# A hybrid decoder step: another layout for one gain, more filler products at the front, and another order of transfers and weight splits in the tail

### Which function is being tuned?

```python
a = rmsnorm(h, g_mix);  h += mixer(a)              # w_in, w_branch, w_out
y = moe(rmsnorm(h, g_ffn))                         # top 4 of 32 experts: w_up, SwiGLU, w_down
h += y
gate = sigmoid(rmsnorm(h, g_ple) @ w_ple_gate)     # 1024 x 1024
h += gate * (p @ w_ple)
out = rmsnorm(h, g_final)                          # 512 prompt rows and 32 sample rows
```

### What was edited?

The gain of the first norm is read from an array with its row repeated 128 times, instead of one row read by all partitions. At the start 8 instead of 10 products of `blank` run, the hold before the first projection grows from 26 to 40 transposes, and a hold of 8 is put ahead of the first expert. In the tail SyncE issues the bias rows (bd3) and the gain gple ahead of the last four down chunks, then one gate chunk; the other two gate chunks are issued between the loads of the rows (hq), behind the last scatter; the final gains come after those. Only one gate chunk is rounded and split ahead of the last block's result; the two others stand around the first tile's n_high and n_low. VectorE waits for the final gains ahead of the first output rows.

```diff
@@ -462,7 +462,7 @@
                 src = A["x_prompt"][0, P * i:P * i + P] if i < 4 else A["x_sample"].rearrange("n t d -> (n t) d")
                 sp.dma_start(xin[0:ROWS[i], i, :], src).then_inc(x_in[i], 16)
                 if i == 0:
-                    sp.dma_start(gmix[:], A["g_mix"].broadcast_to([P, D])).then_inc(g_in, 16)
+                    sp.dma_start(gmix[:], A["g_mix_rows"]).then_inc(g_in, 16)
                     sp.dma_start(ident[:], A["c_ident"]).then_inc(g_in, 16)
                 if i == 2:
                     sp.dma_start(raw[0][:], A["w_mix"][0]).then_inc(landed[0], 16)
@@ -607,17 +607,22 @@
             e_prev = sp.value_load(tabE[0:1, bass.ds(nb - 1, 1)], min_val=0, max_val=NEXP - 1)
 
 
-            for l in range(DNC):
-                sp.wait_ge(tiles_done, TB + 12 * nb - 16 + l + 1)
-                sp.dma_start(raw[l][:], w_dn[bass.ds(e_prev, 1), l].rearrange("e p n -> (e p) n")).then_inc(landed[l], 16)
-
-            for g in (2, 3, 4):
-                sp.wait_ge(tiles_done, TB + 12 * nb - 16 + g + 3)
-                sp.dma_start(gate_r[g - 1][:], A["w_ple_chunks"][g]).then_inc(landed[g + 2], 16)
             sp.wait_ge(xh_done, nb)
             for g in range(3):
                 sp.dma_start(bd3[NEXP * g:NEXP * g + NEXP].bitcast(F32), bs_dram[:, g % 2, 2 * FF:]).then_inc(bd_in, 16)
             sp.dma_start(gple[:], A["g_ple"].broadcast_to([P, D])).then_inc(gf_in, 16)
+            for l in range(DNC):
+                sp.wait_ge(tiles_done, TB + 12 * nb - 16 + l + 1)
+                sp.dma_start(raw[l][:], w_dn[bass.ds(e_prev, 1), l].rearrange("e p n -> (e p) n")).then_inc(landed[l], 16)
+            sp.wait_ge(tiles_done, TB + 12 * nb - 11)
+            sp.dma_start(gate_r[1][:], A["w_ple_chunks"][2]).then_inc(landed[4], 16)
+            sp.wait_ge(scattered, 16 * nb - 16)
+            for i in range(NT - 1):
+                sp.dma_start(hq[i][:], h_dram[P * i:P * i + P]).then_inc(x_in[i], 16)
+                if i < 2:
+                    sp.dma_start(gate_r[i + 2][:], A["w_ple_chunks"][i + 3]).then_inc(landed[i + 5], 16)
+            for j in range(4):
+                sp.dma_start(hq[4][TS * j:TS * j + TS], h_dram[SEQ:T, QD * j:QD * j + QD]).then_inc(x_in[4], 16)
             g_final = A["g_final"].rearrange("(a d) -> a d", a=1)
             sp.wait_ge(gsum_done, 1)
             sp.dma_start(gfin[:], g_final.broadcast_to([P, D])).then_inc(gf4_in, 16)
@@ -625,11 +630,6 @@
                 cols = slice(QD * j, QD * j + QD)
                 sp.dma_start(gpl4[TS * j:TS * j + TS], A["g_ple"][:, cols].broadcast_to([TS, QD])).then_inc(gf4_in, 16)
                 sp.dma_start(gfi4[TS * j:TS * j + TS], g_final[:, cols].broadcast_to([TS, QD])).then_inc(gf4_in, 16)
-            sp.wait_ge(scattered, 16 * nb - 16)
-            for i in range(NT - 1):
-                sp.dma_start(hq[i][:], h_dram[P * i:P * i + P]).then_inc(x_in[i], 16)
-            for j in range(4):
-                sp.dma_start(hq[4][TS * j:TS * j + TS], h_dram[SEQ:T, QD * j:QD * j + QD]).then_inc(x_in[4], 16)
             for i in range(NT - 1):
                 dst = O["y_prompt"][0, P * i:P * i + P]
                 for hf in range(2):
@@ -1026,8 +1026,7 @@
             act.wait_ge(pick_in, 1)
             act.wait_ge(gs_tr, 1)
             nc.scalar.activation(gT3[:], slot2(3)[0:3 * NEXP, 0:T], ACT.Copy).then_inc(gs_ev, 1)
-            for g in (2, 3, 4):
-                round_ple(g)
+            round_ple(2)
             act.wait_ge(tiles_done, TB + 12 * nb)
             nc.scalar.activation(yh[0:CAP, 0:2 * LB].rearrange("p (b n) -> p b n", b=2), ps[0:CAP, 0:2, 0:LB], ACT.Copy,
                                  scale=gate1[0:CAP, 0:1]).then_inc(yh_done, 1)
@@ -1085,7 +1084,9 @@
                                          slot2(2)[:, 0:KT * TS].rearrange("p (b j t) -> p b j t", b=2, t=TS), ACT.Copy).then_inc(nhi, 1)
 
 
+            round_ple(3)
             n_high(0)
+            round_ple(4)
             in_square(0)
             in_std(0)
             in_square(1)
@@ -1659,8 +1660,7 @@
             turn_act(acT2, nb - 1)
             dve.wait_ge(scattered, 16 * nb - 32)
             side_rows(nb - 2, TB + 12 * nb - 4)
-            for g in (2, 3, 4):
-                split_ple(g)
+            split_ple(2)
             dve.wait_ge(tiles_done, TB + 12 * nb)
             for g in range(SETS):
                 ins = nc.vector.tensor_scalar(yn[32 * g:32 * g + 32, :], ps[CAP:P, g, 0:LB], gate3[CAP:P, g:g + 1], None, ALU.mult)
@@ -1721,10 +1721,11 @@
             dve.wait_ge(gf_in, 16)
             h_rows(0)
             n_low(0)
+            split_ple(3)
             h_rows(1)
             in_rinv(0)
+            split_ple(4)
             n_low(1)
-            dve.wait_ge(gf4_in, 16 * 9)
             h_rows(2)
             in_rinv(1)
             in_rinv(2)
@@ -1736,6 +1737,8 @@
 
             def out_rows(i):
 
+                if i == 0:
+                    dve.wait_ge(gf4_in, 16 * 9)
                 dve.wait_ge(std_out, i + 1)
                 nc.vector.reciprocal(rinvt[:, 1, i:i + 1], stdt[:, 1, i:i + 1]).then_inc(rinv_out, 1)
                 dve.wait_ge(rinv_out, i + 1)
@@ -1785,7 +1788,7 @@
 
             pe.wait_ge(zero_done, 2)
             blank = qbd[:].rearrange("p n x -> p (n x)")
-            for _ in range(10):
+            for _ in range(8):
                 mmul(ps[:, 7, 0:256], blank[:, 0:P], blank, start=True, stop=True)
             pe.wait_ge(g_in, 32)
             def x_turn(i):
@@ -1810,7 +1813,7 @@
 
             for i in range(3):
                 x_turn(i)
-            hold(26, ps[:, 7, 0:P])
+            hold(40, ps[:, 7, 0:P])
             pe.wait_ge(split_done, 1)
             pe.wait_ge(tl_done, 3)
             first_half(0, 0)
@@ -2228,6 +2231,7 @@
             pe.wait_ge(pp_ev, 4)
             pe.wait_ge(tab_done, 1)
             pe.wait_ge(row1_step, 2)
+            hold(8, ps[:, 3, 0:P])
             for k in range(UPC):
                 pe.wait_ge(landed[k], 16 * used[k] + 16)
                 if k == 0:
@@ -2418,6 +2422,7 @@
     arrays["w_ple_chunks"] = np.ascontiguousarray(np.stack(ple))
     arrays["w_down_rows"] = np.ascontiguousarray(
         a["w_down"][0].reshape(NEXP, DNC, 2, P, D).transpose(0, 1, 3, 2, 4).reshape(NEXP, DNC, P, CH))
+    arrays["g_mix_rows"] = np.ascontiguousarray(np.tile(a["g_mix"], (P, 1)))
     arrays["g_ffn_cols"] = np.ascontiguousarray(a["g_ffn"][0].reshape(KT, P).T)
     arrays["conv_cols"] = np.ascontiguousarray(a["conv_w"][0].reshape(3, CT, P).transpose(2, 0, 1))
     arrays["sink_rows"] = np.ascontiguousarray(np.tile(np.repeat(a["sinks"][0], TDEC), 4)[:, None])
```

More of the change, by code:

```diff
@@ L2398 @@
         "x_prompt", "x_sample", "state_conv", "cache_k", "cache_v", "p_prompt", "p_sample", "sinks", "g_ffn",
-        "g_mix", "g_ple", "w_router", "b_router", "w_up", "b_up", "b_down", "g_final")}
+        "g_ple", "w_router", "b_router", "w_up", "b_up", "b_down", "g_final")}
     w_in, w_br, w_out = a["w_in"][0], a["w_branch"][0], a["w_out"][0]
```

### What does the profiler show before the change?

The page is one execution under the profiler, slowest core; times in us unless marked ns, Lnnn a source line. Parts: engine busy times, 40 slices in busy tenths (PEclk is TensorE's granted clock), DMA queues, the critical chain, the costliest instruction groups (busy, mean ns, idle before and its releaser), DMA issues.

```text
span 1556.6 us, 38297 instructions
## 1 busy us (share of the span) xinstructions
PE 1500.9 (96%) x16286; PEld 848.6 (55%) x16286; DVE 713.2 (46%) x1601; ACT 242.9 (16%) x443; POOL 96.0 (6%) x128
## 2 busy tenths in 40 slices
PE   8999999999999999999999999999999999999788
PEld 7999999998443334433443333343333343333387
DVE  5367333444454345543445433444433344545354
ACT  5433322232100000000000000000000000001244
POOL 0000000000000000110010100001010001010000
PEclk9999999999999999999999999999999999999989
DMA  8411222353989999999999999999999999999801
GB/s 261 152 59 51 83 82 84 137 202 119 388 345 393 393 402 406 394 397 395 400 396 387 399 384 392 396 394 395 383 392 382 391 394 398 386 393 400 304 28 45
DMA packets 80394, 474.10 MB, mean 305 GB/s; under 512 B 13694, under 2 KB 18406, under 8 KB 27236
## 3 DMA queue, kind: packets, MB, share of 16 engines
q1 hardware_dynamic: 73188, 455.68, 74.4%
q0 software_dynamic: 7056, 17.56, 4.7%
q10 hardware_dynamic: 96, 0.07, 0.0%
HBM read 460.62 MB, written 20.88 MB: 309 GB/s over the span
## 4 chain that ended last, share of the span: by engine, by line
PE 56%; DMA 35%; SPq 3%; DVE 3%; ACT 1%; issue 1%; DVEq 0%; ACTq 0%
DMA raw<-w_up 32%; PE ps L2186 21%; PE ps L1837 10%; PE ps L2196 9%; PE ps L2027 3%; SPq L598 3%; PE ps L1777 3%; PE ps L1778 2%; PE ps L1779 2%; DMA raw<-w_ple_chunks 2%; PE ps L2183 1%; PE ps L1901 1%; ACT S L797 1%; DVE S L1184 1%; PE ps L2044 0%
## 5 line engine op out<-in xcount | busy, mean ns | idle before, releaser
L2186 PE MATMUL ps<-raw,xT 128*32 128x512 f32 x6072 | 671.1, 595 | 21.8 <-DMA raw<-w_up 21.5
L2186 PEld LDWEIGHTS ps<-raw,xT 128*32 128x32 f32 x6072 | 189.0, 110 | 486.8 <-issue 383.4
L2196 PE MATMUL ps<-raw,acT 128*32 128x256 f32 x6144 | 337.6, 379 | 0.2 <-DMA raw<-w_down_rows 0.2
L2196 PEld LDWEIGHTS ps<-raw,acT 128*32 128x32 f32 x6144 | 200.5, 110 | 144.4 <-issue 17.7
L1574 DVE TENSOR_SCALAR gl<-ps 128x256 f32<-128x256 f32 x96 | 34.8, 418 | 479.7 <-ACT gl L970 479.7
L1607 DVE STREAM_TRANSPOSE acT<-arow 32x192 f32<-32x192 f32 x512 | 189.3, 370 | 7.4
L1598 DVE STREAM_TRANSPOSE xT<-xg 32x256 f32<-32x256 f32 x372 | 161.9, 435 | 15.4 <-DMA xg<-m_rows,ius 9.7
L970 ACT ACTIVATE gl<-ps 128x256 f32<-128x256 f32 x96 | 29.9, 385 | 691.6 <-PE ps L2186 691.6
L1837 PE MATMUL ps<-aTh,wh 128*128 128x272 f32 x512 | 107.4, 291 | 0.0
L1837 PE MATMUL ps<-aTh,wl 128*128 128x272 f32 x512 | 106.0, 289 | 0.0
L1837 PE MATMUL ps<-aTl,wh 128*128 128x272 f32 x512 | 105.6, 288 | 0.0
(11 more groups left out here) (378 smaller groups left out, 1259.9 us busy)
## 6 DMA issues: line engine op xcount, KB each, us to landing
raw<-w_up SPq DMA_DIRECT2D x253, 1024.0 KB, 27.0
raw<-w_down_rows SPq DMA_DIRECT2D x128, 1024.0 KB, 29.1
raw<-w_mix SPq DMA_DIRECT2D x25, 1024.0 KB, 4.9
raw<-w_ple_chunks SPq DMA_DIRECT2D x4, 1024.0 KB, 30.7
ahead<-w_up SPq DMA_DIRECT2D x3, 1024.0 KB, 15.6
xin<-x_prompt SPq DMA_DIRECT2D x4, 512.0 KB, 6.8
hrow<-x_prompt SPq DMA_DIRECT2D x1, 2048.0 KB, 7.8
h_rows<-hrow SPq DMA_DIRECT2D x4, 512.0 KB, 2.6
```

The source lines that it names most:

```text
L2186: ins = mmul(ps[32 * j:32 * j + 32, b, :], xT[:, k, 32 * g:32 * g + 32], w[:, 512 * q:512 * q + 512], start=False, stop=(k == UPC - 1))
L2196: ins = mmul(ps[32 * j:32 * j + 32, bank + b, 0:LB], a, raw[slot][:, D * (k % 2) + LB * q:D * (k % 2) + LB * q + LB], start=(k == 0), stop ...
```

### How long did it take before?

| | before |
|---|---|
| time, median of 3 (lowest to highest) | 1559.43 us (1556.39 to 1560.81) |
| profiled execution: its own time | 1558.41 us |
| profiled execution: span | 1556.6 us |
| PE busy, share of the span | 1500.9 us, 96% |
| DVE busy | 713.2 us, 46% |
| ACT busy | 242.9 us, 16% |
| DMA, mean over the span | 305 GB/s |

### What did the forecast say?

Two joints between stages were taken to bound the kernel where the change acts. Tail 4.5 us net, front clock 1.6 and norm layout 0.5 summed to 6.6 us, so 1552.8 us, range 1548.5 to 1556.5.

### What happened to the run time?

Change in run time: -0.33%.

The change took 1553.47 us (1552.03 to 1554.99, 8 runs) against 1558.69 us before (1555.1 to 1560.81, 8 runs): a ratio of 0.9967, 95% interval 0.9957 to 0.9977, or 5.2 us less. The profiled execution took 1554.48 us of its own, with a span of 1552.6 us, 4.0 us under the span before.

The account below looks back on a forecast made before the run.

Parts of the forecast that it names:

- the 2.1 us of the front: Before the first projection: filler transposes and half-speed work given back, 1.6 us, plus the norm weights' layout, 0.5 us.
- The queues: Tail: with one gate round and split ahead of yh instead of three, yl starts near 1475, about 6 us gained.
- The price of bias and gain ahead of the down weights: Tail: 0.9 MB issued first delays the down projection and gate transfer by up to 2 us; 4.5 us net remains.
- TensorE is busy behind this, so it carries through: Behind the first projection: TensorE has no idle time, so the front's saving reaches the kernel's end.
- The fourteen more transposes ahead of the first projection: Front: they fill 1.6 us of TensorE's 2.24 us gap; full clock on 3.3 us of half-speed work gives back 1.6 us.
- The norm weights' layout, +0.5 us: Front: reading the repeated norm gain may relieve the first transfers and add 0.5 us of gain.
- The way to the other side: Tail: late gate chunks hold gates, ScalarE and VectorE some 12 us, ending near 1565 us; slower given 0.05.
- The eight transposes ahead of the experts: Ahead of the first expert: filler transposes, the one change of order between front and tail, priced at nothing.

### Why was the prediction right in sum and wrong at the front?

The forecast was 1552.8 us; 1553.47 us came. That they lie so close is in part luck: the forecast took 6.6 us from the median of three runs before (1559.43 us), and 5.2 us came, from the median of eight (1558.69 us). Of the sum, the tail came about as forecast (4.5 us forecast, 4.2 us by the medians of the kernels with and without the new tail), the 2.1 us of the front did not. The main cause of the 5.2 us gained is the tail: the result of the last expert block no longer stands in the queues of ScalarE and VectorE behind gate weights that have yet to land. The copy to yh went from 1477.37 to 1473.27 us and yl from 1481.35 to 1477.25. The changed front without the tail took 1557.69 us (0.9999 of before); with the tail as well, 1553.47 us.

- **The queues, right.** Foreseen was that one round and one split, instead of three of each, would stand ahead of yh, for 4.5 us net; 4.1 us were measured at yh and yl, of which 0.7 us come from the earlier end of the expert loop. From the last up product to the first addition to the rows it was 33.5 us instead of 36.9, and from there to the end the length stayed (73.6 us, before 73.5), so an earlier yl was an earlier end. Neither half gave this by itself. With the new order on the two engines alone the kernel took 1555.17 us, and VectorE waited 5.33 us for the rows, which landed behind the gate chunks (the intervals of this kernel and of the full change overlap; the tails in the traces are 36.3 and 33.5 us). With the new order of transfers alone it took 1562.85 us, since the three rounds then wait for chunks that are issued later.
- **The price of bias and gain ahead of the down weights, mis-sized on TensorE.** The prediction allowed up to 2 us, from 0.9 MB at the stream's rate. TensorE's waits for those weights grew by 3.5 us, and its last down projection ended 3.35 us later. The gate chunk, which ends the wait in the tail, landed 2.2 us later by the clock and 2.9 us later counted from the last up product (25.9 instead of 23.1 us), so on the path that counts the bound was passed as well. With bias and gain issued behind, the waits fell to 0.5 us, the gate chunk came 2.1 us earlier after the last up product, and the kernel took 1549.96 us.
- **"TensorE is busy behind this, so it carries through": the step that failed.** Of 2.1 us for the front, the front alone kept nothing that the times can resolve. The fourteen more transposes ahead of the first projection did what was forecast of them: in every trace with them the clock was 1.00 from 19 to 22 us, where it was 0.50. But TensorE was not the only limit behind them, and the runs show two others. First, the expert biases' chain (their landing, GpSimd's addition, ScalarE's rounding bhi, the store of their parts, then ScalarE's copy ksT and the next weight round) made TensorE wait 0.7 us at 35.4 us and 1.0 us at 49.5 us. With the biases loaded earlier these waits vanished, the experts started 1.6 us earlier, and the kernel took 1556.68 us. Second, the experts' weights: TensorE already waited 21.5 us for w_up before the change, nearly all of it from 800 us on, where the DMA share is 1.00 to 1.01. As far as the transfers set the pace there, what is saved ahead comes out only if they start earlier too; how much of the front's gain was lost so was not separated. In the eight traces the time from the experts' first product to the end of their last up product was 1040.2 to 1043.0 us, a spread wider than the front's gain. In the profiled execution of the full change the chain happened to be early, and the experts started 1.5 us ahead of before; why the biases landed earlier there stays open.
- **The norm weights' layout, +0.5 us: no gain was seen.** It was not tried by itself. In the full change the first tile was ready 0.9 us earlier, but the second still waited for its own transfer (ScalarE began it at 8.42 us, before at 8.45). TensorE then idled 2.5 us instead of 1.7 between the two, the granted clock was 0.61 in the next 3 us, and the first projection started 0.7 us later. That the earlier first tile brought the fall is argued, not tested: with the front alone TensorE idled 3.0 us there and the clock stayed at 1.00.
- **The way to the other side** was gate chunks that land too late and hold the gates. With both orders changed no engine waited for the last two chunks: their rounds began at 1477.57 and 1484.04 us, straight behind other work. With the transfers alone it was this that cost most of the 4.4 us lost: the last round began at 1479.28 us, as its chunk landed, and yl came 3.7 us later than before.

The eight transposes ahead of the experts, priced at nothing, were not tried by themselves. In all seven traces with them the up products start at full speed; in the full change the first 72 took 7.93 us instead of 9.63. But in six of the seven TensorE then waited 1.7 to 2.2 us for the next chunk of w_up, where it waited 0.4 us before. Only in the trace with the new order of transfers alone, where the experts started latest (405.2 us), was there no such wait. So what these transposes saved was mostly waited away again, which the forecast did not foresee.

### What carries over to other kernels?

When an engine's queue holds work whose input is still in flight ahead of work whose input is ready, the queue order is the delay; move the late work behind, and then move the transfers so that what the ready work needs lands first. Either move alone can give little, or cost: the two were worth 2.5 us and -5.2 us apart and 4.2 us together on the same front. A saving ahead of a busy engine carries through only if no second chain ends just behind it and the engine does not itself wait for a stream of transfers later, so look at which engines were idle there, and for what.

### What did the runs show of the hardware?

TensorE waited for down chunks (1.4 us until 1459.81, 0.9 us until 1468.69) while the DMA engines were busy for about half of the time or less. Stretches of the full change (the last three columns are clock, DMA share and GB/s):

```profile
1450.00:1455.00 5.00, 4.04 (x80) 2.18 (x72) 4.17 (x12) 0.00 (x0) 0.00 (x0) 1.00 0.68 252
1455.00:1460.00 5.00, 3.62 (x61) 2.02 (x57) 1.47 (x3) 1.41 (x2) 0.18 (x1) 1.00 0.54 220
1460.00:1465.00 5.00, 5.00 (x96) 3.00 (x92) 0.00 (x0) 0.00 (x0) 1.42 (x1) 1.00 0.53 144
1465.00:1470.00 5.00, 4.10 (x76) 2.25 (x72) 0.00 (x0) 0.00 (x0) 0.00 (x0) 1.00 0.18 45
```

The last chunk landed at 1468.69, in a stretch with a share of 0.18, so the wait was not for the bandwidth of the engines together. The Trainium skill, "DMA: Bandwidth & Descriptors" (section "Why a DMA increments its semaphore by 16 and not by 1"), states that one transfer runs on up to 16 engines that finish independently, and that only the full count means all data landed. The trace fits that: a few engines that are behind hold the whole chunk. Which engines those were no trace shows, so this stays an inference.

TensorE's clock differed between kernels with the same front, after idle stretches of 2.5 to 3.0 us. From 11 to 14 us the granted clock was 0.61 in the full change, 0.82 with the new order on ScalarE and VectorE alone, 0.50 with the gain gple issued behind the down weights, and 1.00 with the front alone. In the tail, where TensorE had waited for yl, it came back to 1.00 near 1483 us in the full change, but only at 1488.7 with gple behind: there the stretch from the first row addition to the end took 75.4 us, against 73.6 us. The Trainium skill, "TensorE: Matmul & The Clock Gate" (section "Part 1: The HAM clock gate"), says that the number of slow products varies from run to run of one kernel. These traces fit that, but each kernel was profiled once, so no run here shows it for one kernel.

GpSimd's one addition to the biases, the same instruction on the same shape, took 2.91 us in the trace of the front alone and 5.01 us in that with bias and gain behind the down weights; in both ScalarE's bhi, which waits for it, started right behind.
